# One trunk layer with product-key experts: a third latent block by dense products, half of the prompt's expert rows moved into the product loop, loop over single key tiles

**Profiler page.** One profiled execution on the slowest core, in us unless ns is written; L12 is line 12 of the kernel. 1 busy time (PEld: TensorE's weight loads), 2 busy tenths in 40 slices (PEclk: granted clock), 3 DMA queues, 4 the chain that ended last, 5 costly groups with the idle time before them and its releaser, 6 DMA issues.

```text
span 2367.6 us, 19474 instructions
## 1 busy us (share of the span) xinstructions
PE 1987.9 (84%) x6686; PEld 1156.1 (49%) x6686; DVE 1488.5 (63%) x2945; ACT 363.4 (15%) x889; POOL 889.6 (38%) x816
## 2 busy tenths in 40 slices
PE   4999898667887999868899999988886787877884
PEld 2445654223743444335556666555554454545552
DVE  1322523664157588987765788866775677776778
ACT  3101222101112121136660000000000000000000
POOL 1000000001002656665620245664564566655653
PEclk7999998889898999988899999999998898998898
DMA  8345111003615888889976799999999999999995
GB/s 307 111 142 204 67 36 36 0 0 120 221 54 196 319 314 291 295 310 344 356 269 263 279 389 385 359 408 408 408 409 411 408 408 408 410 408 406 404 410 217
DMA packets 193616, 662.48 MB, mean 280 GB/s; under 512 B 16239, under 2 KB 32826, under 8 KB 183856
## 3 DMA queue, kind: packets, MB, share of 16 engines
q0 software_dynamic: 115392, 421.56, 47.1%
q1 hardware_dynamic: 78128, 239.69, 26.3%
HBM read 638.59 MB, written 22.59 MB: 279 GB/s over the span
## 4 chain that ended last, share of the span: by engine, by line
PE 30%; DMA 25%; DVE 9%; POOL 7%; issue 4%; ACT 2%; DVEq 0%; SPq 0%; POOLq 0%; ACTq 0%
DMA RA<-in_peer_v,RA 21%; POOL RA L730 6%; PE bank L1970 6%; PE bank L2047 6%; PE bank L2061 5%; PE bank L1688 4%; PE bank L2020 4%; DMA W<-in_peer_ut 2%; DVE RA L1506 2%; DMA RA<-in_peer_u,RA 2%; PE bank L1990 2%; PE bank L1942 1%; DVE TA L1618 1%; DVE W L1506 1%; DVE HA L1554 1%
## 5 line engine op out<-in xcount | busy, mean ns | idle before, releaser
L2061 PE MATMUL bank<-W,HA 128*128 128x512 f32 x1024 | 485.5, 630 | 113.1 <-DVE HA L1647 113.1
L2047 PE MATMUL bank<-RA,W 128*128 128x256 f32 x2048 | 466.5, 387 | 52.7 <-DMA W<-in_peer_ut 52.0
L2047 PEld LDWEIGHTS bank<-RA,W 128*128 128x128 f32 x2048 | 397.3, 195 | 139.4 <-DMA W<-in_peer_ut 65.3
L730 POOL DMA_INDIRECT RA<-in_peer_u,RA x256 | 297.9, 1164 | 342.7 <-DVE sml L1601 232.3
L1618 DVE SCALAR_TENSOR_TENSOR TA<-RA,row_gates,TA 128x1024 f32<-128x1024 f32 x254 | 326.6, 1286 | 141.7 <-DMA RA<-in_peer_v,RA 125.6
L2061 PEld LDWEIGHTS bank<-W,HA 128*128 128x128 f32 x1024 | 204.7, 202 | 361.3 <-issue 234.8
L1601 DVE CUSTOM_DVE_ANT_0 RA<-RA,HA 128x1024 f32<-128x1024 f32 x256 | 312.7, 1224 | 106.4 <-DMA RA<-in_peer_u,RA 105.0
L730 POOL DMA_INDIRECT RA<-in_peer_v,RA x256 | 276.9, 1082 | 199.9 <-DVE TA L1618 145.6
L1688 PE MATMUL bank<-W,HA 128*128 128x512 f32 x320 | 143.1, 603 | 6.7 <-ACT HA L778 5.2
L711 POOL DMA_INDIRECT RA<-in_peer_u,RA x86 | 97.6, 1135 | 56.0 <-DVE TA L1506 30.2
L2020 PE MATMUL bank<-RA,W 128*128 128x512 f32 x240 | 114.0, 592 | 0.0
(11 more groups left out here) (332 smaller groups left out, 2203.2 us busy)
## 6 DMA issues: line engine op xcount, KB each, us to landing
W<-in_peer_ut SPq DMA_DIRECT2D x64, 1024.0 KB, 12.8
W<-in_peer_v SPq DMA_DIRECT2D x64, 1024.0 KB, 9.5
W<-in_w_ada SPq DMA_DIRECT2D x12, 2048.0 KB, 12.9
W<-in_peer_wq SPq DMA_DIRECT2D x8, 2048.0 KB, 12.2
cells<-W SPq DMA_DIRECT2D x8, 2048.0 KB, 10.3
W<-in_w_in SPq DMA_DIRECT2D x7, 2048.0 KB, 8.0
W<-in_w_out SPq DMA_DIRECT2D x4, 2048.0 KB, 8.4
DA<-cells SPq DMA_DIRECT2D x8, 1024.0 KB, 24.5
```

What stands on the lines that cost most here:

```text
L730: g.indirect_dma_start(out=rows[n % RSLOTS], out_offset=None, in_=io["peer_u" if what == "dot" else "peer_v"], in_offset=bass.IndirectOffs ...
L2047: ins = MM(ps[:, a * ND * P:(a + 1) * ND * P], utile[(p + 2) % 3][:, a, k, :], h2T[:, k, 1 + NG:NB, :], start=(k == 0), stop=(k == KD - 1))
L2061: ins = MM(bank[2 * b + j][:, :], act_w[p % 2][:, a, b * P:(b + 1) * P], vtile[(p + 2) % 3][:, a, j * 512:(j + 1) * 512], start=(p == 0 an ...
```

**Old kernel.**

| | before |
|---|---|
| time, median of 3 runs (range) | 2365.95 us (2364.36 to 2369.42) |
| profiled execution: its own time, its span | 2370.1 us, 2367.6 us |
| TensorE, VectorE, ScalarE, GpSimd busy | 84%, 63%, 15%, 38% of the span |
| moved over the span | 662.48 MB, mean 280 GB/s |
| product loop, first and last matmul | 1239 to 2342 us |

**Reference program.**

```python
def _peer(h, w_q, sub_keys, u_tab, v_tab):
    ...
    q = (hf @ w_q).reshape(T, PEER_HEADS, 2, PEER_DQ // 2).astype(F32)
    s = jnp.einsum('thpd,hpkd->thpk', q, sub_keys.astype(F32))
    v1, i1 = lax.top_k(s[:, :, 0], PEER_TOPK)
    v2, i2 = lax.top_k(s[:, :, 1], PEER_TOPK)
    cand = (v1[..., :, None] + v2[..., None, :]).reshape(T, PEER_HEADS, PEER_TOPK * PEER_TOPK)
    cidx = (i1[..., :, None] * N_KEYS + i2[..., None, :]).reshape(T, PEER_HEADS, PEER_TOPK * PEER_TOPK)
    top_s, pos = lax.top_k(cand, PEER_TOPK)
    idx = jnp.take_along_axis(cidx, pos, axis=-1).reshape(T, PEER_HEADS * PEER_TOPK)
    gates = jax.nn.softmax(top_s, axis=-1).reshape(T, PEER_HEADS * PEER_TOPK).astype(h.dtype)
    ...
        u = jnp.take(u_tab, ib, axis=0)
        a = jax.nn.gelu(jnp.einsum('td,tkd->tk', xb, u))
        ve = jnp.take(v_tab, ib, axis=0)
        return jnp.einsum('tk,tkd->td', gb * a, ve)
```

**Modification.** Three latent blocks go through the dense products and one is gathered (`ND`, `NG`). Of the prompt's 128 rows 64 are gathered ahead of the loop and 64 in it, before the latent block's 128. The cell groups (96 for 64) no longer run between the prompt's rows but after them. The routing for the dense blocks works on six instead of four score rows at a time. The loop runs over 128 single key tiles, with a pair's tables still loaded together; three blocks take six of the eight banks for the sums, and two are left for the products ahead of the gelu. Buffers move to fit.

```diff
@@ -42,17 +42,18 @@
...
-NG = 2
-ND = 2
-ROWS = NG * P
+NG = 1
+ND = 3
+XROWS = 64
+XSTEPS = XROWS // 8
+ROWS = P - XROWS + P
...
-STEPS = NKEYS // 8 + 1
-CELL_STEP = 10
-EXPERT_PAIR = (3, 9, 14, 19)
+EXPERT_PAIR = (3, 9)
+NCELL = ND * P // 4
...
@@ -515,17 +512,13 @@
...
         def row_place(n):
 
-            c = n // TOPK
-            return c % 2, c // 2 * TOPK + n % TOPK
-
-        def row_share(p):
-
-            early = 3 * (min(p, 19) - 4)
-            if p <= 4:
-                return 0
-            return early + (ROWS + TOPK - 45) * max(p - 19, 0) // (NPAIR - 19)
-
-        DENSE_ROWS = [(row_share(p), row_share(p + 1)) for p in range(NPAIR)]
+            return (0, XROWS + n) if n < P - XROWS else (1, n - (P - XROWS))
+
+        def row_share(n):
+
+            return (ROWS + TOPK) * n // NKEYS
+
+        DENSE_ROWS = [(row_share(n), row_share(n + 1)) for n in range(NKEYS)]
...
@@ -720,15 +710,19 @@
...
+            g.wait_ge(s["prompt_topk"], 2)
+            g.wait_ge(s["pu_used"], XROWS)
+            g.wait_ge(s["s_read"], NQ)
             for what, n in row_steps(0, ROWS + TOPK):
                 rows = urow if what == "dot" else vrow
-                if what == "dot" and n % (2 * TOPK * 2) == 0:
-                    g.wait_ge(s["topk_done"], 5 + n // (4 * TOPK))
+                b, at = row_place(n)
+                if what == "dot" and b == 1 and at % (4 * TOPK) == 0:
+                    g.wait_ge(s["topk_done"], 5 + at // (4 * TOPK))
...
-                b, at = row_place(n)
+                numbers = IDXP[:, at // TOPK, at % TOPK:at % TOPK + 1] if b == 0 else IDX[:, 0, at:at + 1]
...
@@ -970,27 +966,15 @@
...
             def prompt_gelu(i):
-                if i < NQ:
+                if i < XSTEPS:
                     act.wait_ge(s["pu_used"], (i + 1) * PSTEP)
                     c = slice(i * PSTEP, (i + 1) * PSTEP)
                     A.activation(pgelu[:, c], pdots[:, c], ACT.Gelu_apprx_tanh).then_inc(s["pgelu_ready"], 1)
...
-            for st in range(STEPS):
-                heads, cells = list(step_heads(st)), list(step_cells(st))
-                if st == CELL_STEP:
-                    expert_exp(GATED, 4)
...
+            for st in range(XSTEPS + 1):
+                heads = list(step_heads(st))
                 for k in range(PSTEP):
...
@@ -1002,15 +986,18 @@
...
-                    for g in cells[len(cells) * k // PSTEP:len(cells) * (k + 1) // PSTEP]:
-                        hot_scaled(g)
-                        if g:
-                            cells_out(g - 1)
...
+                prompt_gelu(st)
+            expert_exp(GATED, 4)
+            for j in range(3):
+                act.wait_ge(s["key_filled"], j + 1)
+                A.copy(keyT[j], bank[4 + j][:, 0:ND * P]).then_inc(s["key_ready"], 1)
+            for g in range(NCELL):
+                hot_scaled(g)
+                if g:
+                    cells_out(g - 1)
+            cells_out(NCELL - 1)
...
@@ -1023,19 +1010,19 @@
...
-            for p in range(NPAIR):
...
-                A.activation(glu[p % 3].rearrange("p a c t -> p (a c t)"), bank[4 + p % 4][:, :], ACT.Gelu_apprx_tanh).then_inc(
+            for n in range(NKEYS):
...
+                A.activation(glu[n % 3].rearrange("p c t -> p (c t)"), bank[6 + n % 2][:, 0:ND * P], ACT.Gelu_apprx_tanh).then_inc(
                     s["glu_ready"], 1)
...
@@ -1387,27 +1374,26 @@
...
             def halves(R, S):
-                return ([S[:, q, a, :] for q in range(4) for a in range(2)], [R["topv"][:, q, a, :] for q in range(4) for a in range(2)],
-                        [R["topi"][:, q, a, :] for q in range(4) for a in range(2)])
+                return tuple([x[:, q, a, :] for q in range(R["q"]) for a in range(2)] for x in (S, R["topv"], R["topi"]))
...
-                link(V.tensor_tensor(oh, pos.unsqueeze(2).to_broadcast([P, 64, TOPK]),
-                                     iota16.unsqueeze(1).to_broadcast([P, 64, TOPK]), ALU.is_equal))
-                oh4 = R["onehot"].rearrange("p (b q j) -> p b q j", b=4, j=TOPK)
-                link(V.tensor_tensor(oh4, oh4, R["topif"][:, :, half, :].unsqueeze(2).to_broadcast([P, 4, TOPK, TOPK]), ALU.mult))
+                link(V.tensor_tensor(oh, pos.unsqueeze(2).to_broadcast([P, 16 * R["q"], TOPK]),
+                                     iota16.unsqueeze(1).to_broadcast([P, 16 * R["q"], TOPK]), ALU.is_equal))
+                oh4 = R["onehot"].rearrange("p (b q j) -> p b q j", b=R["q"], j=TOPK)
+                link(V.tensor_tensor(oh4, oh4, R["topif"][:, :, half, :].unsqueeze(2).to_broadcast([P, R["q"], TOPK, TOPK]), ALU.mult))
...
@@ -1525,23 +1511,23 @@
...
-                    route(route_p, S, k, keyb[0][:, :, cols])
+                    route(route_d, S, k, keyb[0][:, :, cols])
                 else:
-                    pick(route_p, 1, keyb[1][:, :, cols])
+                    pick(route_d, 1, keyb[1][:, :, cols])
...
@@ -1553,31 +1539,24 @@
...
-            for st in range(STEPS):
-                slices, cells = step_slices(st), list(step_cells(st))
-                if st == CELL_STEP:
-                    dve.wait_ge(s["exp_done"], 1)
-                    normalize(route_p, GATED.rearrange("p b (h k) -> p b h k", h=PH), 1)
-                if st < NQ:
+            for st in range(XSTEPS + 1):
+                slices = step_slices(st)
+                if st < XSTEPS:
...
-                for g in cells[:len(cells) // 2]:
-                    hot_group(g)
-                if st < NQ:
...
@@ -1585,10 +1564,16 @@
...
-                for g in cells[len(cells) // 2:]:
-                    hot_group(g)
-            prompt_sum(NQ - 1)
-            dve.wait_ge(s["psum_ready"], 2 * NQ)
+            prompt_sum(XSTEPS - 1)
+            for st in range(XSTEPS + 1, 10):
+                for j, k in step_slices(st):
+                    dense_slice(j, k)
+            dve.wait_ge(s["exp_done"], 1)
+            normalize(route_d, GATED.rearrange("p b (h k) -> p b h k", h=PH), 1)
+            dve.wait_ge(s["psum_ready"], 2 * XSTEPS)
+            dve.wait_ge(s["key_ready"], 3)
+            for g in range(NCELL):
+                hot_group(g)
...
@@ -1636,33 +1622,33 @@
...
-            for p in range(NPAIR):
-                r = p // (GSPAN // 2)
...
+            for n in range(NKEYS):
+                r, p = n // GSPAN, n // 2
+                dve.wait_ge(s["glu_ready"], n + 1)
+                if n % GSPAN == 0:
                     dve.wait_ge(gtile_full[r % 2], 16 * (r // 2 + 1))
...
+                if n >= 2:
+                    dve.wait_ge(s["v_used"], n - 1)
+                V.tensor_tensor(act_w[n % 2].rearrange("p (c t) -> p c t", c=NCHUNK), glu[n % 3], gtile[r % 2][:, n % GSPAN, :, :],
                                 ALU.mult).then_inc(s["act_ready"], 1)
-                for j, k in pair_slices(p):
-                    row_slice(j, k)
...
+                row_work(*DENSE_ROWS[n])
...
@@ -1996,19 +1982,8 @@
...
-            for st in range(STEPS):
-                heads, cells = list(step_heads(st)), list(step_cells(st))
-                if st == CELL_STEP:
-                    pe.wait_ge(s["gates_ready"], 1)
-                    pe.wait_ge(s["s_read"], NQ)
-                    for b in range(ND):
-                        for j in range(2):
-                            ins = nc.tensor.transpose(bank[4][:, (j * ND + b) * P:(j * ND + b + 1) * P], keyb[j][:, b, :], ident[:, :])
-                    ins.then_inc(s["key_filled"], 1)
-                    for b in range(ND):
-                        ins = nc.tensor.transpose(bank[5][:, b * P:(b + 1) * P], GATED[:, b, :], ident[:, :])
-                    ins.then_inc(s["key_filled"], 1)
-                    pe.wait_ge(s["key_ready"], 2)
+            for st in range(XSTEPS + 1):
+                heads = list(step_heads(st))
...
@@ -2031,38 +2006,46 @@
...
                         prompt_row((st - 1) * PSTEP + k)
-                        for g in cells[len(cells) * k // PSTEP:len(cells) * (k + 1) // PSTEP]:
-                            cell_group(g)
-            pe.wait_ge(s["psum_ready"], 2 * NQ)
-            pe.wait_ge(s["stage_filled"], NPAIR)
-
...
+            pe.wait_ge(s["gates_ready"], 1)
+            pe.wait_ge(s["s_read"], NQ)
+            for j in range(3):
+                for b in range(ND):
+                    x = GATED[:, b, :] if j == 2 else keyb[j][:, b, :]
+                    ins = nc.tensor.transpose(bank[4 + j][:, b * P:(b + 1) * P], x, ident[:, :])
+                ins.then_inc(s["key_filled"], 1)
+            pe.wait_ge(s["key_ready"], 3)
+            for g in range(NCELL):
+                cell_group(g)
+            pe.wait_ge(s["psum_ready"], 2 * XSTEPS)
+            pe.wait_ge(s["stage_filled"], NCELL)
+
+            def before_gelu(n):
+
+                p, a = n // 2, n % 2
+                if a == 0:
+                    pe.wait_ge(utile_full[p % 3], 16 * (p // 3 + 1))
+                if n >= 2:
```

(159 more changed lines are left out.)

55 lines of the change are left out of this document (12 added, 43 removed).

**Outcome.** The edit cost 8.0% of the run time.

The kernel after takes 2554.61 us (2553.66 to 2556.37, four runs) against 2365.15 us for the one before (also four runs): 1.080 times the time, 95% interval 1.0781 to 1.0818. The forecast was 2615 us with a range from 2570 to 2675, so the direction was right and the time lies 15 us under the range.

A forecast was written before the change was run, and what follows sets the result against it. The prediction took the loop to change from DMA-bound to TensorE-bound: 1240 us to its start + 25 until the first product + 1323 - 10 already done + 26 of tail, with some 10 of stalls: 2615 us, 8 in 10 between 2570 and 2675.

The forecast's parts named there:

- That the queues bind the loop before, and TensorE after: Product loop: DMA-bound before at 404 GB/s, 64 pairs in 1103 us; TensorE-bound after, growing by some 220 us.
- That columns set the pace, so that a pair of key tiles costs 1.5 times as much, 20.7 us: Product loop on TensorE: the third block makes a pair 1.5 x 13.8 = 20.7 us, the loop 1323 us.
- That the longer routing makes the cells (the dense gates) start where they did, near 1040 us: Ahead of the loop: half the prompt's rows go, VectorE's routing is 1.5 times as long; cells start near 1040 us.
- That 96 cell groups take about 2.05 us each, 197 us, so that the loop again starts near 1240 us: Cell stage, bound by ScalarE: four scalings of 0.32 us, a 0.58 us copy, with handovers about 2.05, 197 us.
- That the 64 prompt rows moved into the loop save nothing: Ahead of the loop: half the prompt's rows go, yet the loop again starts near 1240 us, so nothing is saved.
- The smaller terms: Around the loop: 25 us until the first product, 10 already done, 26 of tail, some 10 of stalls.

**Why the direction was right and the time too high.**

The main cause of the measured outcome is the third dense block's work on TensorE. The product loop, from its first to its last matmul, went from 1102.5 to 1324.8 us. With that block's products alone left out, the new kernel's loop takes 941.7 us and the kernel 2175.86 us; the block costs 383 us of loop time, and all else that the change does there gives back 161 us.

- **That the queues bind the loop before, and TensorE after.** Right. Before, from 1540 to 2342 us, the queues moved 404 GB/s at a full share, and in the loop TensorE waited 165 us; with 64 of the 256 gathered rows left out, the old kernel took 2234.48 us, its loop 124 us less. (That leaves out the rows' work on VectorE too, but VectorE was busy for 559 of those 802 us and itself waited for rows.) After, TensorE is busy for 985 of 985 us, and taking 64 more rows out of the loop changes it from 1324.8 to 1325.0 us.
- **That columns set the pace, so that a pair of key tiles costs 1.5 times as much, 20.7 us.** Right: 20.62 us. A record of 512 columns takes 5.15 / 12 = 0.43 us, one of 384 columns 5.16 / 16 = 0.32 us, both 0.84 ns a column, and each matmul of the program is two records. The Trainium skill, "FP8 and Floating Point Precision", section "TensorE Precision Notes", says that a true float32 product takes four passes through the array. If a pass takes one cycle a column, an estimate from these four passes at 2.4 GHz is 1.67 ns a column; the trace agrees with 2 x 0.84 ns.
- **That the longer routing makes the cells (the dense gates) start where they did, near 1040 us.** Nearly right. TensorE waits 29 us for the routing on VectorE and transposes the keys from 1041.8 us on (1031.2 before); the first matrix of a cell group is scaled at 1046.0 us (1037.2 before).
- **That 96 cell groups take about 2.05 us each, 197 us, so that the loop again starts near 1240 us.** This is the step that failed, in size. In a group VectorE makes one-hot matrices, ScalarE scales four and copies a result, and TensorE multiplies in between. ScalarE does pace the groups: it was busy for 158.98 of 160 us, and with three buffers in place of two for these matrices the kernel took 2554.17 us, the same. But a group takes 1.65 us, and the 96 take 160 us. The forecast took the copy at its recorded length (0.58 us) and the scalings at their busy time, 0.32 us each, and added 0.19 us for hand-overs. Records on this engine overlap: scalings start 0.295 us apart, the copy takes 0.47 us until the next start, 4 x 0.295 + 0.47 = 1.65 us. The hand-overs lie beside ScalarE's work and cost nothing while it is full. The loop started at 1205.8 us, 34 us before the forecast; without this miss the sum would have been 2581 us, inside its range. The Trainium skill, "ScalarE: Activation LUTs", section "What ACT_TABLE_LOAD costs", says that back-to-back activations overlap by about 93 ns. The trace before agrees, with 390 ns recorded and 295 ns from start to start; after, the recorded length is longer (481 ns) at the same pace.
- **That the 64 prompt rows moved into the loop save nothing.** Wrong as put. With all prompt rows ahead of the loop the new kernel takes 2711.15 us: the move saves 156 us, since the gathers run beside a loop that TensorE binds. What hid it is the cell groups: 64 of them ran beside the rows before, and 96 now run behind them, 160 us of their own. With all rows ahead, the loop starts at 1361.4 us, 122 us later than before; the move takes 156 us off that.
- **The smaller terms.** Of the 60 us too many, 34 are the cells. 6 are the wait from the loop's first matmul to the first sum, the first product behind the gelu (19 us, not 25). Some 17 lie in the loop from there on (1305.8 us, not 1323): 64 pairs of 20.62 us are 1320 us, three products ahead of the gelu were already done, which takes off 15.5 us rather than 10, and stalls add 1 us rather than 10. 3 are the tail. The range had no room for all of them on one side.

**What to carry to other kernels.**

Price a group of short instructions by the distance from start to start in the timeline, not by the recorded lengths, and add no hand-over where the engine that paces it never waits. Moving work from a full DMA queue to TensorE pays only up to where TensorE is full too: here 124 to 161 us were to be had from the queue, and the third block's products cost 383 us. Beside a stage that another engine binds, a transfer can be free: 64 rows cost the loop after nothing and the stage ahead of it 156 us. That was a gain of the change, which the cell groups and the third block used up.

**What the runs showed that was not expected.**

- The granted clock stayed at 1.00, that is 2.4 GHz, through 985 us in which TensorE never stopped. Before, with 165 us of waits in the loop, the mean from 1540 to 2342 us was 0.91, a mixture of the two levels, 1.2 and 2.4 GHz. The waits so cost more than their length: of the old loop's 1102.5 us TensorE waited 165 and was busy for 937.5, where its matmuls at the full clock need 882. The 55 us between are an estimate of what the lower clock cost.
- With the queues at 404 GB/s a gather of 512 KB landed 16.3 to 16.5 us after its issue (medians of the two tables); after, at 274 GB/s, 6.2 to 6.7 us; with the third block's products left out, the queues full again, about 20 us.
- In the cell stage the next limit lay 0.10 us behind ScalarE: with two of four scalings left out, 0.59 us less work a group, the groups became only 0.10 us shorter and the kernel 7.5 us.
